# A block of a hybrid RG-LRU layer: the bf16 narrowing of the convolved input runs on ScalarE instead of VectorE

**Profiler page.** One profiled execution on the slowest core, in us unless ns is written; L12 is line 12 of the kernel. 1 busy time (PEld: TensorE's weight loads), 2 busy tenths in 40 slices (PEclk: granted clock), 3 DMA queues, 4 the chain that ended last, 5 costly groups with the idle time before them and its releaser, 6 DMA issues.

```text
span 2084.4 us, 30507 instructions; the slowest of 8 cores (2074.1 to 2084.4 us)
## 1 busy us (share of the span) xinstructions
PE 1897.6 (91%) x11732; PEld 1150.6 (55%) x11732; DVE 1058.9 (51%) x1206; ACT 749.2 (36%) x843; POOL 114.2 (5%) x196
## 2 busy tenths in 40 slices
PE   0678899898997999999997999999999999999987
PEld 0344444443454666666664665565665655656666
DVE  3527778788665111111354436545555365455547
ACT  3249678666786000000121331221321312212233
POOL 0000000000000000000000000000000000000025
PEclk9999999999999999999998999999999999999998
DMA  9964762322534433533636434353442443534404
GB/s 246 209 200 149 162 161 82 82 42 42 100 62 88 81 61 64 99 71 72 129 80 129 73 70 81 61 92 71 81 82 53 90 82 61 93 71 80 82 1 162
DMA packets 41709, 197.83 MB, mean 95 GB/s; under 512 B 3936, under 2 KB 18528, under 8 KB 20832
## 3 DMA queue, kind: packets, MB, share of 16 engines
q0 software_dynamic: 19008, 136.85, 36.3%
q1 hardware_dynamic: 22560, 59.05, 8.6%
HBM read 324.33 MB, written 8.39 MB: 160 GB/s over the span
## 4 chain that ended last, share of the span: by engine, by line
PE 71%; DVE 12%; ACT 7%; issue 5%; DMA 3%; SPq 1%; DVEq 0%; ACTq 0%; POOLq 0%
PE ps L582 29%; PE ps L361 16%; PE ps L602 12%; PE ps L535 4%; PE ps L399 3%; DVE xc L969 3%; PE ps L431 3%; PE ps L633 2%; DVE rr L1040 2%; DMA xm<-xmT 2%; DMA xs<-xmT 2%; DVE ii L1033 1%; ACT xc L715 1%; DVE sb_c L913 1%; SPq L1268 1%
## 5 line engine op out<-in xcount | busy, mean ns | idle before, releaser
L582 PE MATMUL ps<-h2T,slab 128*128 128x342 bf16 x4128 | 600.6, 307 | 0.0
L582 PEld LDWEIGHTS ps<-h2T,slab 128*128 128x128 bf16 x4128 | 399.9, 97 | 200.5 <-issue 2.9
L399 PE MATMUL ps<-hT,slab 128*128 128x342 bf16 (+1 forms) x1456 | 235.7, 318 | 32.5 <-DVE zT L934 19.9
L602 PE MATMUL ps<-gated,slab 128*128 128x512 bf16 x1152 | 250.1, 379 | 0.0
L361 PE MATMUL ps<-hT,slab 128*128 128x342 bf16 x1536 | 230.5, 308 | 0.0
L1160 DVE TENSOR_TENSOR xr<-ps,xr 128x1024 f32<-128x1024 f32 x144 | 172.2, 1220 | 98.1 <-PE ps L602 98.1
L399 PEld LDWEIGHTS ps<-hT,slab 128*128 128x128 bf16 x1456 | 144.8, 101 | 125.4 <-issue 45.6
L1127 DVE SCALAR_TENSOR_TENSOR acv<-upv,par_s,acv 128x1024 f32<-128x1024 f32 x88 | 112.8, 1281 | 196.3 <-ACT acv L854 196.3
L361 PEld LDWEIGHTS ps<-hT,slab 128*128 128x128 bf16 x1536 | 149.5, 97 | 75.8
L602 PEld LDWEIGHTS ps<-gated,slab 128*128 128x128 bf16 x1152 | 112.7, 98 | 134.7
L1127 DVE SCALAR_TENSOR_TENSOR acg<-upg,par_s,acg 128x1024 f32<-128x1024 f32 x88 | 112.7, 1281 | 116.8 <-ACT acg L854 116.8
(11 more groups left out here) (130 smaller groups left out, 1830.1 us busy)
## 6 DMA issues: line engine op xcount, KB each, us to landing
slab<-w_up POOLq DMA_DIRECT2D x44, 1024.0 KB, 7.9
slab<-w_inp POOLq DMA_DIRECT2D x36, 1024.0 KB, 10.0
xt<-xw SPq DMA_DIRECT2D x24, 1024.0 KB, 7.5
slab<-w_dn POOLq DMA_DIRECT2D x22, 1024.0 KB, 8.1
xT<-xpT POOLq DMA_DIRECT2D x12, 1024.0 KB, 20.2
xm<-xmT SPq DMA_DIRECT2D x16, 514.0 KB, 23.1
xs<-xmT SPq DMA_DIRECT2D x48, 171.0 KB, 3.5
wst<-w_lx SPq DMA_DIRECT2D x8, 1024.0 KB, 14.3
```

The costliest lines, as they stand in the source:

```text
L399: last = pe.matmul(ps[:, bk, 0:c1 - c0], lhsT=wv[:, k, w0:w0 + 128], rhs=hT[:, k, c0:c1], start=(k == 0), stop=(k == KC - 1))
L582: last = pe.matmul(ps[:, 3 * wi + g, 0:GW], lhsT=wv[:, k, wi * 128:wi * 128 + 128], rhs=h2T[:, g, k, :], start=(k == 0), stop=(k == KC - 1))
L602: last = pe.matmul(ps[:, d0 + nb, :], lhsT=wd[cl // 2][:, cl % 2, m * 128:(m + 1) * 128], rhs=gated[H % 2][:, cl, nb * 512:(nb + 1) * 512] ...
```

**Old kernel.**

| | before |
|---|---|
| time, median of 3 runs (us) | 2087.61 (2087.48 to 2089.53) |
| the profiled execution: its time, its span (us) | 2086.02, 2084.4 |
| spans of the 8 cores (us) | 2074.1 to 2084.4 |
| TensorE busy, whole span | 91% |
| VectorE busy, whole span | 51% |
| ScalarE busy, whole span | 36% |
| 240 to 450 us: TensorE, VectorE, ScalarE busy (us of 210) | 184.75, 164.16, 143.92 |
| 450 to 540 us (of 90) | 76.89, 74.14, 58.77 |
| 540 to 660 us (of 120) | 108.39, 75.58, 98.48 |
| the narrowing, L974, x32, one (us) | 0.694 |

**Task.**

```python
xc = causal_dwconv(lru_x, lru_conv_w) + lru_conv_b          # 4 taps
r = jax.nn.sigmoid(jnp.einsum('bshi,hij->bshj', xh, w_a) + b_a)   # xh = xc by heads
i = jax.nn.sigmoid(jnp.einsum('bshi,hij->bshj', xh, w_x) + b_x)
log_a = -LRU_C * jax.nn.softplus(-lam) * r
a = jnp.exp(log_a)
u = jnp.sqrt(-jnp.expm1(2.0 * log_a)) * (i * xf)
# h_t = a_t * h_(t-1) + u_t, then gated, projected, merged with a second branch,
# and followed by a gated ConvFFN and a last RMSNorm
```

**Patch.** VectorE no longer narrows `xc` to bf16 behind the taps. ScalarE does it with a Copy activation: for unit i+1 directly behind the square root of unit i, and for unit 0 behind the scaling of the weights of the last channel blocks. The wait for the third tap that VectorE had before its narrowing now stands before its next reader of `xc` (L1029).

```diff
--- before.py
+++ after.py
@@ -714,6 +714,12 @@
                     act.wait_ge(xcb_done, i - 1)
                 act.activation(out=xc[i % 2][:, :], in_=ab[i % 2][:, 3:1027], func=AF.Identity,
                                scale=colp(P_CW4 + c * 4 + 3), bias=colp(P_CB + c)).then_inc(xc_init, 1)
+
+            def xc_cast(i):
+                act.wait_ge(tap_done, 3 * i + 3)
+                if i >= 1:
+                    act.wait_ge(result, RESULT_NO[("gx", i - 1)])
+                act.activation(out=xcb[:, :], in_=xc[i % 2][:, :], func=AF.Copy).then_inc(xcb_done, 1)
 
             def gate_tanh(i, which):
                 act.wait_ge(result, RESULT_NO[(("ga", "gx")[which], i)])
@@ -764,6 +770,7 @@
             scale_weights(2)
             xc_start(0)
             scale_weights(3)
+            xc_cast(0)
             tile_squares(9)
             for i in range(NU):
                 q, c = i % 2, i % 8
@@ -787,6 +794,8 @@
                 act.wait_ge(a2_done, i + 1)
                 act.activation(out=rr[q][:, :], in_=rr[q][:, :], func=AF.Sqrt, scale=-1.0,
                                bias=1.0).then_inc(root_done, 1)
+                if i + 1 < NU:
+                    xc_cast(i + 1)
                 for p in PLAN[i][1]:
                     read_piece(p)
                 if i < 14:
@@ -968,10 +977,6 @@
                         dve.wait_ge(tap_done, 3 * i + s)
                     dve.scalar_tensor_tensor(out=xc[q][:, :], in0=ab[q][:, tap:tap + 1024], scalar=colp(P_CW4 + c * 4 + tap),
                                              in1=xc[q][:, :], op0=ALU.mult, op1=ALU.add).then_inc(tap_done, 1)
-                dve.wait_ge(tap_done, 3 * i + 3)
-                if i >= 1:
-                    dve.wait_ge(result, RESULT_NO[("gx", i - 1)])
-                dve.tensor_copy(out=xcb[:, :], in_=xc[q][:, :]).then_inc(xcb_done, 1)
 
             dve.memset(sm[:, 72:73], EPS).then_inc(const_done, 1)
             dve.memset(onesf[:, :], 1.0).then_inc(const_done, 1)
@@ -1026,6 +1031,7 @@
                 for p in PLAN[i][0]:
                     read_piece(p)
                 dve.wait_ge(tanh_done, 2 * i + 2)
+                dve.wait_ge(tap_done, 3 * i + 3)
                 dve.scalar_tensor_tensor(out=ii[q][:, :], in0=ii[q][:, :], scalar=1.0, in1=xc[q][:, :],
                                          op0=ALU.add, op1=ALU.mult).then_inc(ix_done, 1)
                 dve.wait_ge(ix_done, i + 1)
```

**After the run.** New time over old: 0.9969, so close to no change.

The kernel became a little faster. Over 20 runs of each, the ratio of the times, after to before, is 0.9969 with a 95% interval of 0.9958 to 0.9980, so 0.31% or 6.5 us of 2,091. The median of all 20 runs is 2,085.64 us, and 2,091.22 us for the kernel before; the profiled execution took 2,084.89 us. Some executions of every kernel run at a lower clock on one die; the ratios, and the medians of the experiments, leave them out.

What follows compares the result with a forecast made beforehand. Three engines were taken as nearly level in the 32 recurrence units, VectorE and TensorE busy for most of each. Minus 5 us, nothing in the last eight and plus 3 us gave minus 2 us: 2085.6 us, range 2079 to 2094 us.

Steps and rivals of the forecast that it cites:

- the three chances: Whole kernel's time: faster by over 0.2% 0.32, within 0.2% 0.42, slower by over 0.2% 0.26.
- The gain of a unit: Roughly ten units whose end VectorE sets: about 0.5 us each, minus 5 us; at most 0.68 us before the square root limits.
- the gain was to be cancelled: First 14 units, squares and tanh behind the narrowing: TensorE's 0.90 us wait roughly doubles, ScalarE's 1.20 us idle is used up.
- A loss of 3 us in about four units that TensorE sets: Units where TensorE has more pieces to work off: plus 0.5 to 1 us each in about four, plus 3 us.
- The last window gains nothing: Last eight units: VectorE already waits 1.38 us for the square root, so its shorter stream brings nothing.
- The way to the other side: Some ten units without TensorE slack: later gate product delays each by 1.1 us against about 4 us gained; kernel takes 2095 us.

**Why the prediction was right in direction and about a third of the size.**

**What the change does to the time, and why.** The kernel went to 0.9969 of its time. An interval is here the time from one unit's scan to the next, the median over the cores; interval k ends with the scan of unit k. In the middle of the 32 units VectorE's stream sets the length of a unit, and it is 0.86 us shorter without the narrowing: 0.69 us of work and 0.17 us of waiting for the third tap. With a pass of the same form put back on VectorE, its result read by nobody, and everything else as in the change, two such units returned from 13.19 and 16.03 us to 14.11 and 16.95 us (before the change 14.05 and 16.90), and the kernel took 1.0024 times the time of before. That is the main cause, shown.

**The forecast was 2 us less** against a measured ratio of 0.9969 (6.5 us). The measured 2,085.64 us lies in the stated range of 2,079 to 2,094, and that it falls on the forecast 2,085.6 us is luck: the forecast started from the 2,087.61 us of three runs, and over 20 runs the kernel before takes 2,091.22 us. The outcome, faster by over 0.2%, had the second of the three chances, 0.32. The way was right, a small gain from VectorE's stream with part of it given back, but the terms of the sum were not.

- *The gain of a unit, put at 0.5 us and bounded at 0.68 us, was mis-sized.* The bound was the distance from the end of the square root to the second multiplication, which needs it, read in one unit. The idea was right and the unit was not typical. Before the change this slack was 1.07 us or more in intervals 9, 12, 13, 17, 19, 20 and 21, and there VectorE can gain its whole 0.86 us. It was 0.33 us in intervals 3, 10, 11 and 14, in which ScalarE has an extra eviction ahead of the exponentials, as in the unit that was read. The least distance that the traces show is 0.11 us, so 0.22 us can be gained with a slack of 0.33, and 10 and 11 gained just that. The unit that was read had 0.68 us and gained 0.58; 0.35 us of its slack came from a stop of VectorE, one of those that both engines make at fixed places in their streams of instructions (last section). Intervals 8, 9, 12, 13 and 17 to 21 gained 0.59, 0.87, 0.70, 0.86, 0.86, 0.58, 0.51, 0.86 and 0.86 us: 6.7 us in nine units, where 5 us in ten were forecast. Intervals 8, 12 and 19 fall short of 0.86 by such stops, which show there after the change: VectorE's of 0.37 us between two taps in 8, ScalarE's of 0.28 us ahead of the square root in 12, and VectorE's of 0.35 us ahead of the scan in 19. In the kernel that narrows on ScalarE for units 8 to 23 only, no stop shows in 12 and 19, and they gained 0.87 and 0.86 us.
- *In units in which ScalarE takes squares of raw tiles the gain was to be cancelled,* by the squares and the tanh behind the narrowing. That did not happen. Intervals 8 to 13 all have these squares, and four of them gained 0.59 to 0.87 us. The other two gained 0.22 us, which looks like the forecast but has the cause given above, the square root: without any narrowing they have the same length. ScalarE's idle time of 1.20 us was used up, as said, and TensorE's wait for the tanh went from 0.90 to 1.12 us in place of doubling.
- *A loss of 3 us in about four units that TensorE sets:* the size was near, the place and the engine were wrong. The clear losses are two units at the start, plus 1.07 and 1.61 us, and there ScalarE's stream comes late, with the squares, 3.29 us of weight scaling and the narrowing ahead of the tanh and the next convolution; VectorE waited 3.52 us for it in place of 1.71. In sum the first seven intervals lost 1.7 us. Without any narrowing they took 117.4 us, with it on ScalarE 121.3 us.
- *The last window gains nothing:* right. VectorE's wait for the square root went from 1.38 to 2.25 us, and four of the eight intervals are unchanged. That the last ten intervals lose 1.6 us was not foreseen. Of this 0.28 and 0.35 us are one stop of ScalarE and one of VectorE. On average over the cores interval 24 took 0.54 and interval 31 0.69 us more, with 0.3 us won back in 22 and 23; why is open, and without any narrowing interval 31 is as long.
- *The way to the other side, ten units losing 1.1 us through the later gate product,* did not occur: the kernel without any narrowing, whose gate products are not delayed, has the same middle units (87.2 and 86.8 us for twelve of them) as the change (87.1 and 86.8).

Intervals 14 and 15, whose length jumps with TensorE's clock (below), make up 1.5 us of the gain. In interval 14 cores with the same number of slow matmuls gained 0.50 us; the rest is that fewer cores had slow ones in the second execution, and that this comes from the change is not shown.

**What to carry to other kernels.**

Price a pass that leaves an in-order stream at its length plus the wait that only it had, and compare it with the slack of the next engine in several units, not in one: here the slack behind the square root was 0.33, 0.68 and 1.09 us in different units, and they gained 0.22, 0.58 and 0.86 us. An operation moved to a less busy engine costs nothing where nobody waits for that engine, and close to its full length where its stream is the one that comes last; so look at each stretch of the loop by itself. To tell "shorter stream" from "different order", leave the move in and put a pass of the same form, whose result nobody reads, back. A difference of 0.3 us in one unit can come from the place that an instruction has in its engine's stream and say nothing about the work.

**What the runs showed of the hardware.**

**The clock.** TensorE's granted clock fell for a few us behind a long wait. Core 7 of the kernel after, in interval 3:

```profile
204.34 2.50 PE L399 MATMUL ps<-hT,slab 128*128 128x343 bf16 x16
209.53 0.59 PE L438 MATMUL ps<-xcb,gwx_s 128*128 128x512 bf16 x2 [2.70 <-ACT rr L733]
209.96 4.18 PE L399 MATMUL ps<-hT,slab 128*128 128x343 bf16 x16
```

Clock by stretch, core 7 of the kernel after; columns: stretch, its length, then busy time (and instructions) of PE, PEld, DVE, ACT and POOL, the granted clock, DMA share and GB/s:

```profile
197.00:204.00 7.00, 7.00 (x35) 3.22 (x33) 6.54 (x6) 6.91 (x8) 0.00 (x0) 1.00 0.00 0
209.50:214.20 4.70, 4.67 (x20) 2.54 (x21) 3.35 (x3) 4.62 (x6) 0.00 (x0) 0.64 1.05 152
214.20:221.00 6.80, 6.80 (x33) 3.13 (x32) 5.43 (x5) 5.52 (x6) 0.00 (x0) 1.00 1.00 183
```

The second stretch begins behind the wait of 2.70 us; 16 matmuls took 4.18 us in it and 2.50 us before it. A mean of 0.64 means that it ran mostly at 1.2 GHz and went back to 2.4 GHz. Slow matmuls of this kind show in intervals 6, 7, 14, 15 and 22 among others, and the lengths of 6, 7, 14 and 15 differ between cores of one execution. Interval 14 goes with their number: before the change it took 18.46 us on the core that had none and 21.13 us on the cores with 17, after it 17.96 and 20.63 us. Intervals 17 to 21 agree within 0.02 us on all eight cores in both kernels. So a difference of a us or two in the sum is settled by reading the steady units, not the total.

**Stops that go by the place in the stream.** Timeline, core 7, kernel after: the scan of interval 19, the stop of ScalarE in interval 25, and the wait of VectorE that ends with it:

```profile
469.59 2.35 DVE L1046 TENSOR_TENSOR_SCAN rr<-ab,small,ii 128x1024 f32<-128x1024 f32 x1 [0.59 <-DVE ii L1039]
...
552.64 1.28 ACT L795 ACT_TABLE_LOAD   x1 [0.35 <-ACT rr L792]
...
555.11 1.22 DVE L1039 SCALAR_TENSOR_TENSOR ii<-ii,rr 128x1024 f32<-128x1024 f32 x1 [2.52 <-ACT rr L795]
```

The scan waits 0.24 us for its input in the unit before and 0.59 us here. If the instructions of VectorE are numbered from 0 as the traces have them, semaphore waits counted, an extra 0.35 us stands at number 187, 315, 443, 571, 699, 827, 1083 and 1211: at a distance of 128 or twice that, in one or more of the five kernels at each place, and on all cores alike. Where it does not show, VectorE was waiting for another engine or still at work on a long instruction. ScalarE has the same with 0.28 us, at 443, 571, 699 and 955 for example. A change that takes instructions out of every unit moves these stops to other units. That explains why VectorE stopped in interval 29 of two kernels only, and a good part of what looks like scatter between units: interval 18 has such a stop before the change and not after, 19 after and not before. What the engines do at these places no run shows.
